# One, one, two, then four query units after each v0 unit, turns of y later, four cache copies ahead of blocked loads: an eight-core fp32 decoder step

## The chip, the cores and the metric

The kernel runs on all 8 cores of one Trainium2 chip, in one launch. The cores do not talk to each other: each computes its share of the prompt's tokens and one of the eight samples. The metric is the time of one execution on the device in microseconds, that of the slowest core, as the median of three runs.

## The reference, cut to what matters

Two layers. Layer 0 is a gated convolution module, layer 1 a dilated attention in three groups, each followed by a LayerNorm over `ALPHA * x + mixer(x)`. The change lies in the first projections of layer 1 and in the LayerNorm ahead of them:

```python
# layer 0:  fp = conv_mixer(...)
yp = layer_norm(ALPHA * yp + fp, norm_g[0], norm_b[0])       # y in the kernel
# layer 1 (dilated_attn_mixer):
h = jnp.einsum('btd,de->bte', x, w_in)                       # D -> (3*3+1)*E columns
qkv = h[..., :n_qkv].reshape(B, T, N_GROUPS, 3, N_HEADS, HEAD_DIM)
z = h[..., n_qkv:]
for g, (window, dil) in enumerate(GROUPS):                   # (128,1), (512,4), (2048,16)
    q, k, v = qkv[:, :, g, 0], qkv[:, :, g, 1], qkv[:, :, g, 2]
    new_kv.append(...)                                       # the last rows of old cache and new keys/values
    o, lse = dilated_group_attn(...)
y = jnp.einsum('bte,ed->btd', o * jax.nn.silu(z), w_out)
```

`new_kv` means that most of each sample's old cache (36 pieces of 480 KB and 8 of 504 KB on each core) is copied from one place in HBM to another. No computation needs these copies; they only have to be done by the end.

## The kernel before, in words

**Layout.** All is fp32, and each product is made of three matmuls on parts rounded to fp32r (`triple`, line 687: hi x hi, hi x lo, lo x hi). The weights come in 122 units of 128 x 1024 numbers (512 KB). Unit n goes through four stations: SP loads it into a landing slot (`load_unit`, line 522), ScalarE writes its rounded part `w_hi` (`hi`, line 1119), VectorE the rest `w_lo` (`lo`, line 1301), TensorE multiplies with both (`project`). `w_hi` and `w_lo` are rings of four: `hi(n)` waits until TensorE is done with unit n - 4. In layer 1 there are six landing slots, and the load of unit n waits until `lo(n - 6)` is done. In the texts the units of layer 1 are numbered from 0; slot r of the list is unit r (in the code `U_L1 + r`).

**Order of layer 1.** `STREAM` is a list written by hand of the units in the order in which TensorE takes them. An entry (b, half, u) is the quarter u of one half (512 columns) of projection b. Four entries make a step, such as ("v0", 0); a step accumulates in PSUM banks of its own and is taken out by VectorE (`take`) once its last unit is done. A unit of v0 holds 18 matmuls (three groups of tokens: 128, 128 and 72), a unit of q0, q1, q2 or z 6 (88 tokens), one of k0 24 shorter ones. Slots r0 to r15 alternate v0 and q0 (half 0, then half 1), r16 to r31 are q1 and q2, r32 to r39 alternate k0 and z.

**What follows a step.** `ENDED` gives the slot after a step's last one. There TensorE turns the tokens of a q step (`turn`, line 918: four transposes into bank 7), VectorE copies them out (`turn_take`, line 1580), and after the second half of a group `fill_queries` (line 1593) makes four small copies. `take` of a v0 step is three copies (line 1552) on VectorE, that of a q step one into `tok` (line 1565), which the turn waits for.

**Turns of y.** `YTURN_AT` names the slots after which TensorE turns the core's own tokens of y (`turn_y`, line 1026, four transposes into bank 7) and VectorE copies them to `y_tok` (line 1657). They wait for `y_own` (line 1541), the last thing that VectorE makes in the LayerNorm. `BANK7` chains all users of bank 7: each waits for the copy-out of the one before.

**Queues.** All loads, stores and copies are issued by SP in one order written by hand. An issue that waits holds up all behind it. `copy_next(n)` issues n cache copies (line 512). `COPY_LN` of them follow the loads of units 4 to 9 in the LayerNorm; `COPY1_AT` are the slots of layer 1 with one copy each; the rest goes out at the end. The loads of units 4 to 7 wait for `lo` of units 0 to 3, those of 8 and 9 (new slots) for nothing. `lo` of unit 3 is made inside the LayerNorm, after the first chunk of y.

**VectorE's order in slot r**: `lo` of unit r + 2, `take` of a step that ends at r, `y_take`, then `turn_take` and `fill_queries` of a step that ended at r - 1.

Of the kernel before, what the change touches and what calls it, by code (L numbers as in the profile page):

```python
# [28 lines left out]
KC = D // P  # L29
# [7 lines left out]
NG = 3  # L37
# [63 lines left out]
def alternate(heavy, light):  # L101
    return [x for pair in zip(heavy, light) for x in pair]


def whole(b, half):
    return [(b, half, u) for u in range(4)]


STREAM = alternate(whole("v0", 0), whole("q0", 0)) + alternate(whole("v0", 1), whole("q0", 1))
STREAM += [x for b in ("q1", "q2") for half in (0, 1) for x in whole(b, half)]  # L110
STREAM += alternate([("k0", j, 0) for j in range(4)], whole("z", 0))
STREAM += [x for b in ("k1", "k2", "v1", "v2") for x in whole(b, 0)]
STREAM += [("k0", j, 0) for j in range(4, KC)]
STREAM += [x for b in ("k1", "k2", "v1", "v2", "z") for x in whole(b, 1)]
SLOTS = len(STREAM)
ends = {x[:2]: r for r, x in enumerate(STREAM)}
STEPS = sorted(ends, key=lambda s: ends[s])
STEP = {s: i for i, s in enumerate(STEPS)}
# [8 lines left out]
def weight_row(n):  # L127
# [60 lines left out]
COPY_RUNS = 64  # L188
COPY_AT = {n: 1 + (n >= 12) for n in range(4, U_Z0)} | {n: 1 for n in range(U_Z0, U_OUT0)} \
    | {n: n % 2 for n in range(U_OUT0, U_L1)}  # L190
COPY1_AT = {5, 9, 55, 57, 59, 61, 70, 73, 76, 77, 78, 79, 80, 81}
COPY_LN = 2

YTURN_AT = {2: 0, 3: 1}
PIECE_AT = {r: t for t, r in enumerate((33, 35, 38, 42, 45, 49, 53))}
KEYS_AT = {r + 1: 1 for r in list(PIECE_AT)[:-2]}
OLD_TOP_AT = 53
# [14 lines left out]
def build(nc, d, o):  # L214
    with ExitStack() as ctx:
# [3 lines left out]
        def sem(name):  # L219
            return ctx.enter_context(nc.semaphore(name))  # L220
# [43 lines left out]
        with ExitStack() as lay1:  # L264
# [8 lines left out]
            v0 = sb("v0_sb", [P, len(WGROUPS), D], where=lay1)  # L273
# [90 lines left out]
        y_lo_done = sem("y_lo_done")  # L364
        own_done = sem("own_done")

        evac = sem("evac")
# [35 lines left out]
        yt_out = sem("yt_out")  # L403
# [33 lines left out]

        own_banks = {("v0", 0): (0, 1, 2), ("q0", 0): (3,), ("v0", 1): (4, 5, 6), ("q0", 1): (0,), ("z", 0): (6,)}  # L440
        rest = [s for s in STEPS if s not in own_banks]
        own_banks |= {s: (1 - i % 2,) for i, s in enumerate(rest)}
        before = {("q0", 1): ("v0", 0), rest[0]: ("v0", 0), rest[1]: ("q0", 1), ("z", 0): ("v0", 1)}
        before |= {s: rest[i] for i, s in enumerate(rest[2:])}

        def step_banks(s):
# [41 lines left out]

        users = [(r, 0, ("y", h), yt_out, h + 1) for r, h in YTURN_AT.items()]
        users += [(r, 1, ("spt", i), spt_out, i + 1) for r, i in SPT_AT.items()]  # L490
# [2 lines left out]
        users += [(r, 4, ("value", t), value_out, t + 1) for r, t in VALUE_AT.items()]  # L493
        users += [(r, 5, ("out", u), mid_done, u + 1) for r, u in OT_AT.items()]
        users.sort(key=lambda x: x[:2])
        BANK7 = {users[i][2]: users[i - 1][3:] for i in range(1, len(users))}


        @block.sync
        def _(sp):  # L500
            copies = iter(COPIES)

            def copy_next(count):
                for _ in range(count):
                    nxt = next(copies, None)
                    if nxt is None:
                        return
                    g, i = nxt
                    n = COPY_ROWS[g] * 2 * D
                    src = d[f"cache{g}"][0:1, NQ * 2 * D + i * n:NQ * 2 * D + (i + 1) * n]  # L510
                    dst = o[f"kept{g}"][0:1, i * n:(i + 1) * n]
                    sp.dma_start(dst.rearrange("a (r m) -> (a r) m", r=COPY_RUNS),
                                 src.rearrange("a (r m) -> (a r) m", r=COPY_RUNS)).then_inc(copied, 16)

            def load_unit(n):
                if n >= UNITS:
                    return
                if PREV[n] is not None:
                    wait_lo(sp, PREV[n])
                    if PREV[n] in STRIP_UNITS:  # L520
                        sp.wait_ge(unit_used, PREV[n] + 1)
                sp.dma_start(land(n), d["w_units"][weight_row(n)]).then_inc(w_landed[SLOT[n]], 16)
# [84 lines left out]
            load_tiles(1)  # L607
            load_unit(U_L1 + LAND + 1)
            sp.dma_start(mask_s[:, :], d["mask_s"]).then_inc(masks_in, 16)
            load_unit(U_L1 + LAND + 2)  # L610
            load_unit(U_L1 + LAND + 3)
            load_unit(U_L1 + LAND + 4)
            load_unit(U_L1 + LAND + 5)
            copy_next(COPY_LN)

            def store_step(s):

# [19 lines left out]
            for r in range(ALL):  # L637
# [3 lines left out]
                if r == GB_AT:  # L641

                    sp.wait_ge(tile_used, NPIECE)
                    for i, name in enumerate(("norm_g", "norm_b")):
                        sp.dma_start(tiles[0:NOS, i, 0:D], d[name].to_broadcast([NOS, D])).then_inc(gb_in, 16)
                if r in COPY1_AT:
                    copy_next(1)
# [32 lines left out]
        def _(pe):  # L680
# [168 lines left out]
            def project(r):  # L849

                n = U_L1 + r
                b, half, u = STREAM[r]
                outs = step_banks((b, half))
                wait_lo(pe, n)
                if u == 0 and (b, half) in before:
                    pe.wait_ge(evac, STEP[before[b, half]] + 1)
                if b == "k0":
                    for k in range(KC):
                        mm = triple(outs[0][:, 0:NWIN], n, k, y_hi[:, k, C_OWN:NY], y_lo[:, k, C_OWN:NY],
                                    k == 0, k == KC - 1)  # L860
                    mm.then_inc(unit_used, 1)
                    return
                for c in range(2):
                    k = 2 * u + c
                    if r < 8:
                        pe.wait_ge(y_lo_done, k + 1)
                    for (a, size), out in zip(rows(b), outs):
                        mm = triple(out[0:size, :], n, None, y_hi[:, k, a:a + size], y_lo[:, k, a:a + size],
                                    k == 0, k == KC - 1, slice(c * HALF, (c + 1) * HALF), True)
                if b in STRIPS:  # L870


                    if u == 0 and STRIP[(b, half)]:
                        pe.wait_ge(strip_out, STRIP[(b, half)])
                    elif u == 0:
                        pe.wait_ge(evac, STEP["q0", 0] + 1)
                    for c in range(2):
                        for e in range(2):
                            t = 2 * c + e
                            at = c * HALF + e * (HALF // 2)  # L880
                            mm = pe.matmul(B[3][32 * t:32 * t + 32, 0:HALF // 2], y_samp[:, 2 * u + c, :],  # L881
                                           land(n)[:, at:at + HALF // 2], start=u == 0, stop=u == 3)
                mm.then_inc(unit_used, 1)
# [136 lines left out]
            def turn_y(half):  # L1020

                pe.wait_ge(own_done, 2)
                if half:
                    pe.wait_ge(yt_out, 1)
                for c in range(4):
                    mm = pe.transpose(B[7][0:NOS, c * P:(c + 1) * P], y_own[:, 4 * half + c, :], ident[:, :])
                mm.then_inc(yt_done, 1)
# [45 lines left out]
            for r in range(ALL):  # L1073
                if r < SLOTS:
                    project(r)
                else:
                    project_out(r - SLOTS)
                if r in YTURN_AT:
                    turn_y(YTURN_AT[r])
                if r in SPT_AT:  # L1080
# [9 lines left out]
                if r in NEW_SCORE_AT:  # L1090
                    g = NEW_SCORE_AT[r]
# [862 lines left out]
```

## Time and profile before

| what | value |
|---|---|
| time, median of 3 runs | 486.77 us (486.58 to 486.90) |
| the profiled execution's own time | 486.05 us |
| its span on the slowest core (4) | 484.3 us |
| spans of the cores 0 to 7 | 480.0, 481.5, 483.3, 481.6, 484.3, 482.2, 480.7, 482.8 us |
| granted TensorE clock, means of the cores | 0.990 to 0.997 |
| busy on core 4: TensorE, VectorE, ScalarE, GpSimd | 97%, 75%, 42%, 1% |
| moved by the DMA queues | 121.6 MB, mean 251 GB/s |

How to read it: shares are of the span. TensorE's busy time counts matmuls whose ends are modelled and overlap the next one's start, so a short wait can hide in it; starts of rows are exact. All times of rows are on core 4 unless a group says otherwise, in us from the start of the span.

### The profile page before, as it was taken

To read this page: it belongs to the slowest core of one execution; us is meant where nothing else is said; L and a number is where in the kernel's file an instruction comes from. 1 tells how busy PE (TensorE), PEld (TensorE's weight loads), DVE (VectorE), ACT (ScalarE), POOL (GpSimd) and SP (SyncE) were. 2 spreads that over 40 slices of the span, in tenths; PEclk is the share of its full clock that TensorE was granted. 3 is DMA by queue.
4 is the path that set the end of the run, shared out by engine and by line. 5 is a ranking of instruction groups with operands and counts; after the bars stand their busy time and mean duration, and the time that the engine had idled before them with its cause. 6 is when DMAs were issued, how large, how long until landed. Compare 5 with 4: busy or idle time off the path is not lost.

```text
span 484.3 us, 9219 instructions; the slowest of 8 cores (480.0 to 484.3 us)
## 1 busy us (share of the span) xinstructions
PE 470.2 (97%) x3653; PEld 370.0 (76%) x3653; DVE 362.9 (75%) x717; ACT 201.9 (42%) x277; POOL 2.7 (1%) x12
## 2 busy tenths in 40 slices
PE   9999999999999999999999999999999999999993
PEld 8998888988889999986776558865568766666671
DVE  2799978999887976959564997576675565677886
ACT  3752012211327744538334554452652343344552
POOL 0000000000000000001000000000000000000000
PEclk9999999999999999979999999999999999999998
DMA  7999877989875989887988899988979699997991
GB/s 188 326 355 253 251 199 195 222 265 203 259 224 148 245 243 249 221 281 214 267 216 244 245 316 306 329 304 288 339 229 270 189 306 295 316 272 239 220 248 66
DMA packets 35406, 121.60 MB, mean 251 GB/s; under 512 B 6804, under 2 KB 10004, under 8 KB 32996
## 3 DMA queue, kind: packets, MB, share of 16 engines
q1 hardware_dynamic: 35364, 121.02, 86.3%
q8 instruction: 29, 0.48, 0.4%
q14 instruction: 13, 0.11, 0.1%
HBM read 106.20 MB, written 27.34 MB: 276 GB/s over the span
## 4 chain that ended last, share of the span: by engine, by line
PE 44%; DVE 7%; DMA 3%; issue 2%; ACT 2%; DVEq 0%; ACTq 0%
PE pair L687 26%; PE pair L881 4%; DMA landing<-w_units 3%; PE pair L989 2%; DVE w_lo L1301 2%; PE pair L1017 2%; PE pair L934 1%; PE pair L991 1%; PE pair L1000 1%; PE pair L952 1%; DVE res L1416 1%; ACT w_hi L1119 1%; PE pair L907 1%; PE pair L918 1%; DVE res L1411 1%
## 5 line engine op out<-in xcount | busy, mean ns | idle before, releaser
L1301 DVE TENSOR_TENSOR w_lo<-landing,w_hi 128x1024 fp32r<-128x1024 f32 (+2 forms) x124 | 146.0, 1184 | 25.1 <-ACT w_hi L1119 21.0
L1119 ACT ACTIVATE w_hi<-landing 128x1024 fp32r<-128x1024 f32 x118 | 123.6, 1054 | 89.5 <-PE pair L687 44.4
L687 PE MATMUL pair<-w_hi,y_hi 128*128 128x512 f32 (+2 forms) x176 | 73.7, 419 | 0.7 <-DVE w_lo L1301 0.6
L687 PE MATMUL pair<-w_hi,y_lo 128*128 128x512 f32 (+2 forms) x176 | 69.4, 394 | 0.0
L687 PE MATMUL pair<-w_lo,y_hi 128*128 128x512 f32 (+2 forms) x176 | 69.4, 394 | 0.0
L1366 DVE SCALAR_TENSOR_TENSOR acc<-u_in,vec_sb,acc 128x358 f32<-128x358 f32 (+1 forms) x160 | 57.4, 442 | 0.0
L695 PE MATMUL pair<-x_hi,w_hi 128*128 128x260 f32 x256 | 52.5, 286 | 1.0 <-DVE x_lo L1301 1.0
L695 PE MATMUL pair<-x_hi,w_lo 128*128 128x260 f32 x256 | 51.4, 282 | 0.0
L695 PE MATMUL pair<-x_lo,w_hi 128*128 128x260 f32 x256 | 51.4, 282 | 0.0
L687 PEld LDWEIGHTS pair<-w_hi,y_hi 128*128 128x128 f32 (+2 forms) x176 | 30.2, 172 | 19.9 <-issue 7.4
L687 PE MATMUL pair<-y_hi,w_hi 128*128 128x376 f32 (+1 forms) x128 | 42.5, 332 | 0.3 <-DVE w_lo L1301 0.3
L695 PEld LDWEIGHTS pair<-x_hi,w_hi 128*128 128x128 f32 x256 | 39.5, 188 | 2.9 <-issue 2.0
L687 PE MATMUL pair<-y_hi,w_lo 128*128 128x376 f32 (+1 forms) x128 | 41.3, 323 | 0.0
L687 PE MATMUL pair<-y_lo,w_hi 128*128 128x376 f32 (+1 forms) x128 | 41.3, 323 | 0.0
L695 PEld LDWEIGHTS pair<-x_hi,w_lo 128*128 128x128 f32 x256 | 39.5, 188 | 0.0
L695 PEld LDWEIGHTS pair<-x_lo,w_hi 128*128 128x128 f32 x256 | 39.3, 188 | 0.0
L687 PEld LDWEIGHTS pair<-w_lo,y_hi 128*128 128x128 f32 (+2 forms) x176 | 30.2, 171 | 10.7
L687 PEld LDWEIGHTS pair<-w_hi,y_lo 128*128 128x128 f32 (+2 forms) x176 | 30.3, 172 | 7.8
L711 PE MATMUL pair<-u_rep,bands 128*32 128x358 f32 (+1 forms) x640 | 32.9, 366 | 0.0
L1182 ACT ACTIVATE sg<-pair 128x520 f32<-128x520 f32 x8 | 4.8, 605 | 65.9 <-PE pair L695 65.9
L1233 ACT ACTIVATE probs<-probs,neg_top 80x584 f32<-80x584 f32 x16 | 12.5, 783 | 46.3 <-DVE neg_top L1621 46.3
L711 PEld LDWEIGHTS pair<-u_rep,bands 128*32 128x32 f32 x640 | 17.4, 117 | 14.9 <-issue 13.9
(201 smaller groups left out, 667.5 us busy)
## 6 DMA issues: line engine op xcount, KB each, us to landing
landing<-w_units SPq DMA_DIRECT2D x118, 512.0 KB, 7.2
kept<-cache SPq DMA_DIRECT2D x36, 480.0 KB, 8.5
u_rep<-u_in SPq DMA_DIRECT2D x32, 283.0 KB, 6.8
tiles<-k_pieces SPq DMA_DIRECT2D x6, 1024.0 KB, 9.3
tiles<-v_pieces SPq DMA_DIRECT2D x6, 1024.0 KB, 8.2
kept<-cache SPq DMA_DIRECT2D x8, 504.0 KB, 13.5
u_in<-xu SPq DMA_DIRECT2D x8, 290.0 KB, 8.3
res<-xy SPq DMA_DIRECT2D x1, 1536.0 KB, 14.4
```

The lines of the kernel that those rows point to most:

```text
L687: mm = pe.matmul(out, *ops, start=first and q == 0, stop=last and q == 2)
L695: mm = pe.matmul(out[:, a:a + NX // 2], w[:, s, w_at], x[:, k, a:a + NX // 2], start=k == 0 and q == 0, stop=k == KC - 1 and q == 2)
L711: mm = pe.matmul(conv_bank(j)[g * IB:(g + 1) * IB, at:at + size], bands[:, j % 2, g, m, :], u_rep[:, j % 2, g, x], start=m == 0 and at == ...
L881: mm = pe.matmul(B[3][32 * t:32 * t + 32, 0:HALF // 2], y_samp[:, 2 * u + c, :], land(n)[:, at:at + HALF // 2], start=u == 0, stop=u == 3)
L907: mm = pe.matmul(out[at:at + NQ, e * (HALF // 2):(e + 1) * (HALF // 2)], sel[:, e, :], strips[:, i % 2, :], start=True, stop=True)
L918: mm = pe.transpose(B[7][:, c * size:(c + 1) * size], tok[0:size, TOK[s], c * P:(c + 1) * P], ident[0:size, 0:size])
L989: pe.matmul(S[:, S_AT:512], qT[r, 0, j, 0:NOWN], kT0[r, j, :], start=True, stop=True)
L1017: mm = pe.matmul(o_cols(h), probsT[0:n, h % 2, at, :], v, start=at == 0, stop=at == NPT - 1)
L1119: act.activation(w_hi[:, n % RING, :], land(n), ACT.Copy).then_inc(hi_done, 1)
L1233: act.activation(probs[0:NOWN, h % 2, :], probs[0:NOWN, h % 2, :], ACT.Exp, scale=-1.0, bias=neg_top[0:NOWN, h:h + 1], accum_out=total[0:N ...
L1301: return dve.tensor_tensor(out, x, hi_.bitcast(F32), ALU.subtract)
L1366: dve.scalar_tensor_tensor(out=a, in0=x, scalar=scale, in1=a, op0=ALU.mult, op1=ALU.add).then_inc(tap, 1)
```

## The change

Three edits. First, the order of the 32 units at the head of layer 1: after the v0 units come one, one, two, and then four query units each, in the order q0, q1, q2. So the v0 units stand at r0, r2, r4, r7, r12, r17, r22 and r27; (q0,0) ends at r6, (v0,0) at r7, (q0,1) at r11, (q1,0) at r16, (q1,1) at r21, (q2,0) at r26, (v0,1) at r27 and (q2,1) at r31. From r32 the list is as before. PSUM banks and what each step waits for are set anew for this order. Second, the turns of y follow r8 and r9, not r2 and r3; the first user of bank 7 is now the turn of (q0,0), which waits for all of y. Third, four cache copies go out in the LayerNorm, ahead of the load of unit 6, where two went out behind the load of unit 9; the copies at r5 and r9 are gone.

```diff
-STREAM = alternate(whole("v0", 0), whole("q0", 0)) + alternate(whole("v0", 1), whole("q0", 1))
-STREAM += [x for b in ("q1", "q2") for half in (0, 1) for x in whole(b, half)]
+QUERIES = [x for b in ("q0", "q1", "q2") for half in (0, 1) for x in whole(b, half)]
+TAKES = (1, 1, 2, 4, 4, 4, 4, 4)
+STREAM = [x for i, v in enumerate(whole("v0", 0) + whole("v0", 1))
+          for x in (v, *QUERIES[sum(TAKES[:i]):sum(TAKES[:i + 1])])]
...
-COPY1_AT = {5, 9, 55, 57, 59, 61, 70, 73, 76, 77, 78, 79, 80, 81}
-COPY_LN = 2
+COPY1_AT = {55, 57, 59, 61, 70, 73, 76, 77, 78, 79, 80, 81}
+COPY_LN = 4
...
-YTURN_AT = {2: 0, 3: 1}
+YTURN_AT = {8: 0, 9: 1}
...
-        own_banks = {("v0", 0): (0, 1, 2), ("q0", 0): (3,), ("v0", 1): (4, 5, 6), ("q0", 1): (0,), ("z", 0): (6,)}
+        own_banks = {("v0", 0): (0, 1, 2), ("v0", 1): (5, 6, 0), ("z", 0): (6,)}
+        own_banks |= {(f"q{g}", half): (3 + half,) for g in range(NG) for half in range(2)}
...
-        before = {("q0", 1): ("v0", 0), rest[0]: ("v0", 0), rest[1]: ("q0", 1), ("z", 0): ("v0", 1)}
+        before = {("v0", 1): ("v0", 0), rest[0]: ("v0", 0), rest[1]: ("v0", 1), ("z", 0): ("v0", 1)}
+        before |= {(f"q{g}", half): (f"q{g - 1}", half) for g in range(1, NG) for half in range(2)}
...
-        BANK7 = {users[i][2]: users[i - 1][3:] for i in range(1, len(users))}
+        BANK7 = {users[0][2]: (y_lo_done, KC)} | {users[i][2]: users[i - 1][3:] for i in range(1, len(users))}
...
             sp.dma_start(mask_s[:, :], d["mask_s"]).then_inc(masks_in, 16)
+            copy_next(COPY_LN)
             load_unit(U_L1 + LAND + 2)
             load_unit(U_L1 + LAND + 3)
             load_unit(U_L1 + LAND + 4)
             load_unit(U_L1 + LAND + 5)
-            copy_next(COPY_LN)
...
                     elif u == 0:
-                        pe.wait_ge(evac, STEP["q0", 0] + 1)
+                        pe.wait_ge(evac, STEP["q2", 0] + 1)
...
                 pe.wait_ge(own_done, 2)
-                if half:
-                    pe.wait_ge(yt_out, 1)
+                pe.wait_ge(*BANK7["y", half])
```

## Rows read from the trace of the kernel before

**Rows 1.** The page, part 1: busy time of TensorE, share of the span, instructions.
```profile
PE 470.2 (97%) x3653; PEld 370.0 (76%) x3653; DVE 362.9 (75%) x717; ACT 201.9 (42%) x277; POOL 2.7 (1%) x12
```

**Rows 2.** The view of the cores: span and mean granted clock.
```profile
core 4: 484.3 us, clock 0.990
```

**Rows 3.** TensorE's timeline: start, length, line, operation, count, idle before and releaser.
```profile
228.16 0.39 PE L687 MATMUL pair<-w_lo,y_hi 128*72 128x512 f32 x1
228.60 0.64 PE L1026 MATMUL pair<-ident_sb,y_own 128*88 128x128 f32 x4
...
230.84 0.48 PE L687 MATMUL pair<-w_hi,y_hi 128*128 128x512 f32 x1
...
236.48 0.39 PE L687 MATMUL pair<-w_hi,y_hi 128*128 128x512 f32 x1
...
242.04 0.39 PE L687 MATMUL pair<-w_hi,y_hi 128*128 128x512 f32 x1
...
264.60 0.40 PE L687 MATMUL pair<-w_hi,y_hi 128*88 128x512 f32 x1
...
267.07 0.52 PE L918 MATMUL pair<-ident_sb,tok 88*128 88x88 f32 x4 [0.92 <-DVE tok L1565]
267.38 0.44 PE L687 MATMUL pair<-w_hi,y_hi 128*88 128x512 f32 x1
...
292.33 0.42 PE L687 MATMUL pair<-y_hi,w_hi 128*128 128x328 f32 x1 [0.26 <-DVE w_lo L1301]
...
295.98 0.47 PE L918 MATMUL pair<-ident_sb,tok 88*128 88x88 f32 x4
...
476.22 0.40 PE L687 MATMUL pair<-w_lo,mid_hi 128*88 128x512 f32 x1
```

**Rows 4.** TensorE's waits over the span: who for whom, us, times, longest.
```profile
PE pair L918 <- DVE tok L1565: 1.5, 2, 0.9
...
PE pair L975 <- ACT s_all L1260: 0.4, 1, 0.4
```

**Rows 5.** ScalarE's timeline, a wait for the landing of a unit.
```profile
275.94 1.06 ACT L1119 ACTIVATE w_hi<-landing 128x1024 fp32r<-128x1024 f32 x1 [2.50 <-DMA landing<-w_units]
```

**Rows 6.** Windows: length, engines' busy time (instructions), granted clock, DMA share, GB/s.
```profile
215.00:219.00 4.00, 4.00 (x21) 3.27 (x20) 3.53 (x7) 2.98 (x5) 0.00 (x0) 1.00 0.24 98
...
252.00:258.00 6.00, 6.00 (x28) 4.31 (x26) 2.45 (x2) 2.23 (x3) 0.00 (x0) 1.00 0.95 244
...
276.00:282.00 6.00, 5.33 (x25) 3.22 (x24) 4.74 (x6) 4.18 (x4) 0.00 (x0) 1.00 1.02 300
```

**Rows 7.** The page, part 6: DMA issues, count, KB each, median us to landing.
```profile
landing<-w_units SPq DMA_DIRECT2D x118, 512.0 KB, 7.2
kept<-cache SPq DMA_DIRECT2D x36, 480.0 KB, 8.5
```

**Rows 8.** VectorE's timeline in the head of layer 1.
```profile
228.47 1.22 DVE L1301 TENSOR_TENSOR w_lo<-landing,w_hi 128x1024 fp32r<-128x1024 f32 x1
...
240.85 1.88 DVE L1552 COPY v_sb<-pair 128x512 f32<-128x512 f32 x3 [3.19 <-PE pair L687]
242.65 1.21 DVE L1301 TENSOR_TENSOR w_lo<-landing,w_hi 128x1024 fp32r<-128x1024 f32 x1
243.78 0.68 DVE L1565 COPY tok<-pair 88x512 f32<-88x512 f32 x1
...
246.73 0.52 DVE L1580 COPY qT<-pair 128x352 f32<-128x352 f32 x1 [1.13 <-PE pair L918]
...
268.62 0.74 DVE L1593 COPY qz<-qT 64x32 f32<-64x32 f32 x4
```

**Rows 9.** SP's queue: the loads of units 6 to 9.
```profile
206.71 13.67 SPq L522 DMA_DIRECT2D landing<-w_units  x4
```

**Rows 10.** TensorE's timeline on core 2: the first turn of y and the turn after r32.
```profile
226.81 0.64 PE L1026 MATMUL pair<-ident_sb,y_own 128*88 128x128 f32 x4
...
294.50 0.47 PE L918 MATMUL pair<-ident_sb,tok 88*128 88x88 f32 x4
```

## The prediction

> **What bounds the kernel now.** I read the views in this order. The page first: TensorE is busy for 97% of the span [rows 1], so a change that leaves its matmuls alone can only win or lose the few us in which it waits. The change leaves them alone: the same 32 units run before the first k0 unit, in another order. Then the cores: the slowest is core 4 with 484.3 us and a granted clock of 0.99 [rows 2]; I read all else on it. Then the timeline of TensorE on core 4, from the first units of layer 1 to the end of the first k0 unit [rows 3], and the list of its waits [rows 4]. The matmul rows overlap (their ends are modelled), so I read lengths from one start to the next.
>
> A v0 unit (18 matmuls) followed by a q unit (6) takes 230.84 to 236.48 = 5.64 us with a restart in it; over longer stretches it is 5.57, so I take v0 4.18 and q 1.39. The turn of a query step costs 267.07 to 267.38 = 0.31, the first k0 unit 292.33 to 295.98 = 3.65. Now the stretch r16 to r31, sixteen q units in a row with four turns: 16 x 1.39 + 4 x 0.31 = 23.5 us of work, but it lasts from 264.60 to 292.33 = 27.7 us. So 4.2 us are lost there. The timeline marks 0.92 of it, at 267.07: the turn of (q0,1) waits for VectorE's copy of that step into tok, which stood behind the take of (v0,1) [rows 3, 4]. The rest is spread over small waits for w_lo; behind them ScalarE waits for the landing of the weights (2.50 us at 275.94) [rows 5], and while that lasts the DMA engines are full, share 1.02 at 300 GB/s [rows 6]. A unit is 512 KB; at 300 GB/s it takes 1.75 us, and q units eat one every 1.39. The alternating stretch ahead, a unit every 2.8 us, had filled all six landing slots and could not get further ahead.
>
> After the first k0 unit little is left to gain: on core 4 the last matmul starts at 476.22, 180.2 us after the turn at 295.98, and the longest wait of TensorE in it that the list names is the one of 0.4 us for s_all [rows 4].
>
> **The change, part by part.**
>
> *The new order.* r0 to r7 still hold four v0 and four q units; (q0,0) now ends at r6 and (v0,0) at r7. From r8 each v0 unit is followed by four q units. Per five units TensorE needs 4.18 + 4 x 1.39 + 0.31 = 10.05 us, so transfers need 5 x 0.524 MB / 10.05 = 261 GB/s against 377 in the old run of q units. For single units: the load of unit n goes out when w_lo of unit n - 6 is done, and TensorE waits if it has not landed 2.3 us (w_hi 1.06, w_lo 1.22) before r n. I replayed the order by hand from r7's end, 242.04 - 1.05 = 241.0 (the 1.05 is in the part on y): r8 to r11 with both turns of y end at 248.4, r12 (v0) at 252.6, r16 at 258.6, r17 (v0) at 262.8, r21 at 268.7. The tightest is unit 21: w_lo of 15 is done at 255.5, r21 starts at 267.3, so it has to land by 265.0: 9.5 us, where the median landing is 7.2 [rows 7]. So I take the landing waits as gone. The bank, evac and landing waits are rewritten for the order; each points at a step that ended at least a v0 unit earlier, cost 0. The turn of (q0,1) now comes after a v0 unit (r12), 4.2 us behind the step's end; VectorE needs 0.68 for tok plus 1.2 for the w_lo ahead of it: the 0.92 is gone too, and so it is for q1 and (q2,0).
>
> *What becomes late instead.* VectorE's take of a v0 half is three copies, 240.85 to 242.65 = 1.80 us [rows 8], and it starts when the last v0 unit ends. First place: r7. Behind the take stands turn_take of (q0,0), 0.44 (a 0.52 us copy, starts closer); the first turn of y (r8) needs it for bank 7. VectorE is there 1.80 + 0.44 + 0.1 for signals = 2.35 us after r7; TensorE, after the turn (0.31) and unit r8 (1.39), at 1.70. New wait 0.65. Then VectorE has w_lo of 10 (1.13 from start to start), y_take 0.6 (a copy of 88x512 like that into tok), w_lo of 11, y_take, w_lo of 12, w_lo of 13 and tok. w_lo of 10, 11, 12 are done at 244.5, 246.2, 248.0, and r10, r11, r12 start at 245.6, 247.0, 248.4: no wait, 0.4 us of cover at the least. Second place: r27. Take 1.80, turn_take of (q2,0) 0.44, w_lo of unit 30 1.22 = 3.5 us; TensorE wants r30 after 0.31 + 2 x 1.39 = 3.1. New wait 0.4. At r12 and r22 fill_queries (0.74) stands before w_lo of 15 and 25: 0.31 + 0.1 + 0.44 + 0.74 + 1.22 = 2.8 against 3.1, no wait, but only 0.3 to spare [rows 8]. Sum of new waits 1.05; bounds 0.4 (the two takes hidden, as VectorE's starts vary by a tenth here and there and one is just covered) and 2.5 (each of five periods short by 0.3 more, the size of the w_lo waits in rows 3).
>
> *Turns of y from r2, r3 to r8, r9.* TensorE is at 228.39 after r2 (last start 228.16 plus 0.23) and starts r4 at 230.84: 2.45 us, of which 1.39 are r3. The other 1.06 are two turns (0.85) and 0.21 of waiting for y_own. The work moves along, the 0.21 goes, since y_own is long done at r8. VectorE's two y_takes (1.2 us) leave the place where w_lo of 5 and 6 is made; those feed units behind a v0 unit, so nothing there was late and nothing is gained. w_lo of unit 4 (228.47 + 1.22 = 229.69 [rows 8]) is wanted at 229.8 then: 0, or 0.1 lost.
>
> *Copies.* Two of the 480 KB copies leave r5 and r9, and four instead of two go out in the LayerNorm, ahead of the load of unit 6 and of that of unit 7, which blocks SP until w_lo of unit 3. That row shows four loads drawn out over 13.67 us from 206.71 [rows 9]; from 215 to 219 the DMA engines stand at share 0.24 [rows 6]. All four copies, 1.97 MB, fill this hole: at 250 to 300 GB/s 6.6 to 7.9 us behind what is queued until 215, so done at 222 to 223. Units 7 to 9 (1.57 MB, out at 219 to 220.4) then land by 228 to 229.5; unit 7 is wanted by 236.8 - 2.4 = 234.4. Price 0, with 5 us of cover; without the cover it is the slow rival below. The two copies less around 235 to 258 free 3 us of DMA time where share was 0.95 at 244 GB/s [rows 6]; with the queue no longer the limit there I count 0.
>
> **Sum on core 4.** Old: 4.25 + 0.21 lost in this stretch. New: 1.05. Gain 3.4, of which I take off 0.1 for w_lo of unit 4: 3.3 us. The turn at 295.98 moves to 292.7 and the span from 484.3 to 481.0. Does the slowest core stay the slowest? On core 2 it is 226.81 to 294.50 = 67.69 us from the first turn of y to this turn [rows 10], core 4 needs 228.60 to 295.98 = 67.38: it loses as much in the same place, and gains as much. So the order of the cores stays. The profiled execution lasted 486.05, 1.75 above its span, and the median of the three runs is 486.77, 0.72 above that one. 481.0 + 1.75 + 0.72 = 483.5.
>
> **The rivals.**
>
> *A. The transfers still bind in part.* In 252 to 258 the engines were at share 0.95 with only 244 GB/s. If that is all they can give, a unit takes 2.15 us, five take 10.75 against 10.05, and over r8 to r31 (4.8 periods) 3.4 us come back, less some 1.5 that the slots carry which are full when the run begins (the landing margin of 9.5 - 7.2 = 2.3 us, less a reserve): gain 1.4, 485.4. For it: this row. Against: a copy and a store of v0 were in that stretch, and 300 GB/s are shown without them. The Trainium skill, "DMA: Bandwidth & Descriptors", section "Specifications", puts a core's limit at the HBM at about 358 GB/s; by that this rival would not exist, and a unit would take an estimated 1.46 us. The rows do not agree with so high a limit here (300 at share 1.02), so this rival keeps its chance.
>
> *B. The gain is given back later.* The store of (v0,1), 0.66 MB, moves from r15 to r28, close to the 1 MB key pieces from r34; DMA is full there too. At 300 GB/s it is 2.2 us of transfer; if all of it came out as waits, plus the new waits at their upper bound, 3.3 - 2.2 - 1.0 leaves 0.1: 486.6, no change. Against: TensorE now arrives there with full landing slots, where before it arrived starved.
>
> *C. Slower: the copies hold up the first units.* A copy lands in 8.5 us [rows 7]. If four of them were served one after another at that pace, 34 us from about 205 on (they are issued just where the load at 206.71 is now), unit 6 would land at 240, TensorE (r6 wants it at 235.4) would stand 240 + 2.4 - 235.4 = 7 us, and the net would be +3.7: 490.5. It decides from the point at which unit 7 lands later than 234.4. Against: units land within 7.2 us while copies are queued among them, so copies overlap. Also a delay half as long would already eat the gain.
>
> *D. The new waits stay near their lower bound* and other cores gain a little more: 482.6.
>
> **Chances.** Forecast 0.62 (its own range 482.9 to 484.5), A 0.18, B 0.08, C 0.05, D 0.07. About 0.2%, 1 us, is what can be told from no change in this kernel. Faster: forecast, D, A and a little of B, 0.88; within 0.2%: most of B and of small delays as in C, 0.08; slower 0.04. The range leaves out C and B and the far ends: 482.4 to 485.4.
>
> **What would show it.** Right: in the profile after, the first k0 unit ends 3 us or so earlier against the first unit of layer 1; ScalarE's waits for landing between r16 and r31 are gone and its waits for TensorE stand in their place; the turn of (q0,1) has no idle time before it; the first turn of y has some 0.65 us before it, waiting for qT. Wrong: w_lo waits of TensorE in every group of four q units (A), new ones after r32 (B), or idle time before r6 or r7 (C); a distance from the k0 turn to the last matmul other than 180.2.

## The result, and the profile after

The changed kernel takes 0.9957 of the time before (95% interval 0.9936 to 0.9978), measured against executions of the kernel before on the same chip; by the 486.77 us shown above that is 484.7 us, 2.1 us faster (1.1 to 3.1). (About half of the executions on this chip, of either kernel, had a lowered clock on one die and are left out here and below, so that no plain median is given.) A second measurement on another chip gave 0.994 (0.9925 to 0.9955), 2.9 us. The forecast of 483.5 us would have been a ratio of 0.9933. So it was faster, as forecast, and by less: the second interval holds the forecast, the first just misses it, and the mean of the two, 2.5 us, is a quarter short of 3.3. Single executions scatter as much as the change is worth: 485.0 to 488.2 us before and 483.3 to 486.5 after. The profiled one took 486.5, above the stated range of 482.4 to 485.4.

The view of the cores of the changed kernel (span, granted clock), and the page's rows for TensorE, ScalarE's `w_hi` (behind the last `|`: idle time before it, and what ended most of it) and the DMA issues. This page is that of the slowest core, here core 6:

```profile
core 4: 482.1 us, clock 0.990
...
core 6: 484.7 us, clock 0.985
...
PE 469.8 (97%) x3653; PEld 371.2 (77%) x3653; DVE 362.6 (75%) x717; ACT 202.0 (42%) x277; POOL 2.7 (1%) x12
...
L1122 ACT ACTIVATE w_hi<-landing 128x1024 fp32r<-128x1024 f32 x118 | 123.6, 1054 | 89.5 <-PE pair L691 50.7
...
landing<-w_units SPq DMA_DIRECT2D x118, 512.0 KB, 6.3
kept<-cache SPq DMA_DIRECT2D x36, 480.0 KB, 8.4
```

Core 4, on which all was reckoned, went from 484.3 [rows 2] to 482.1. But the slowest core is now core 6, with 484.7: by the two profiled executions alone nothing was gained. Weights land in 6.3 us in the median on core 6; on core 4 it is 6.9, where it was 7.2 [rows 7], and 6.3 to 7.5 over the cores, where it was 6.7 to 7.4. So the landing time hardly moved. Now TensorE on core 4 of the changed kernel, through the new order (lines stand 3 or 4 further down: `triple` 691, `turn` 922, `turn_y` 1029):

```profile
241.33 0.47 PE L922 MATMUL pair<-ident_sb,tok 88*128 88x88 f32 x4
...
244.00 0.61 PE L1029 MATMUL pair<-ident_sb,y_own 128*88 128x128 f32 x4 [0.81 <-DVE qT L1583]
...
253.23 0.47 PE L922 MATMUL pair<-ident_sb,tok 88*128 88x88 f32 x4
...
263.39 0.47 PE L922 MATMUL pair<-ident_sb,tok 88*128 88x88 f32 x4
...
283.58 0.47 PE L922 MATMUL pair<-ident_sb,tok 88*128 88x88 f32 x4
...
287.28 0.46 PE L691 MATMUL pair<-w_hi,y_hi 128*88 128x512 f32 x1 [0.46 <-DVE w_lo L1304]
...
290.13 0.31 PE L691 MATMUL pair<-y_hi,w_hi 128*128 128x328 f32 x1
```

What is to be seen: TensorE has two marked waits left between 220 and 290, and they stand where two new ones were forecast. The turn of (q0,1) at 253.23 has none, where it had 0.92 [rows 3]. The groups of five units follow each other in 10.16 and (263.39 to 283.58, two of them) 10.10 us on average; 10.05 had been reckoned. ScalarE's waits say the same: on core 4 those for a landing between 214 and 296 sum to 1.4 us in three, none after 238, where the old ones summed to 8.8 in twelve, 2.5 the longest [rows 5].

To compare cores and kernels I cut each core's TensorE timeline at three starts: N is from the first row-sum matmul (of two columns) of the LayerNorm ahead of layer 1 (L731, now L735) to the first v0 unit of layer 1; H from there to the turn behind r32; K from there to the last matmul. Means over the eight cores of the profiled execution, smallest and largest in brackets, in us:

| kernel (chips differ) | N | H | K |
|---|---|---|---|
| before, first profile | 10.6 (9.4-12.8) | 77.64 (76.95-78.64) | 180.6 |
| after, first profile | 12.4 (10.7-14.4) | 74.87 (74.74-74.98) | 180.3 |
| same_again | 12.5 (11.4-13.4) | 77.96 (77.04-78.85) | 181.0 |
| copies_only | 12.2 (10.3-13.4) | 77.78 (76.45-78.46) | 181.0 |
| order_and_y | 12.0 (9.7-14.7) | 74.99 (74.70-75.35) | 180.9 |
| y_at_9_11 | 12.1 (11.3-13.1) | 74.13 (74.04-74.27) | 180.7 |
| y_at_2_3 | 12.6 (11.3-14.8) | 74.75 (74.46-74.89) | 181.4 |
| stats_fill | 10.8 (9.8-11.7) | 74.66 (73.95-75.70) | 181.3 |
| v0_take_shared | 12.6 (11.1-14.7) | 73.53 (73.11-74.74) | 180.6 |
| fill_and_share | 11.7 (9.8-13.4) | 73.49 (73.11-74.24) | 181.3 |
| change_again | 10.8 (9.2-13.4) | 75.34 (74.69-77.00) | 180.6 |
| fq_late | 12.1 (10.8-13.4) | 73.92 (73.70-74.07) | 180.4 |
| all_copies_first | 11.0 (9.9-13.4) | 73.41 (73.11-74.21) | 180.6 |
| all_copies_last | 11.3 (9.8-13.3) | 73.37 (73.12-73.88) | 180.3 |

The edits act on H, and H is sharp: it falls by 2.8 us and in the first profile becomes nearly the same on all cores. The end of an execution hangs on the largest of eight sums, and N in it varies by 2 to 5 us between the cores of one execution. Each row is one execution.

### The profile page after: what moved, and what is told of

Same layout as the page of the kernel before. It is cut to its first block, busy times and chain, and to the rows that moved or that the text cites. A ratio compares the mean times of both kernels' runs of the same rounds, so it can differ in the third digit from the quotient of the medians.

```text
span 484.7 us, 9220 instructions; the slowest of 8 cores (478.7 to 484.7 us)
## 1 busy us (share of the span) xinstructions
PE 469.8 (97%) x3653; PEld 371.2 (77%) x3653; DVE 362.6 (75%) x717; ACT 202.0 (42%) x277; POOL 2.7 (1%) x12
## 4 chain that ended last, share of the span: by engine, by line
PE 51%; DVE 4%; issue 1%; ACT 1%; DVEq 0%; ACTq 0%
PE pair L691 32%; PE pair L885 4%; PE pair L993 2%; PE pair L1021 2%; PE pair L938 1%; PE pair L995 1%; PE pair L1004 1%; PE pair L956 1%; PE pair L761 1%; DVE w_lo L1304 1%; PE pair L922 1%; PE pair L911 1%; DVE v_sb L1555 1%; PE pair L754 1%; ACT w_hi L1122 0%
## 5 line engine op out<-in xcount | busy, mean ns | idle before, releaser
L1304 DVE TENSOR_TENSOR w_lo<-landing,w_hi 128x1024 fp32r<-128x1024 f32 (+2 forms) x124 | 145.1, 1183 | 16.8 <-ACT w_hi L1122 11.7
L691 PEld LDWEIGHTS pair<-w_lo,y_hi 128*128 128x128 f32 (+2 forms) x176 | 30.1, 171 | 10.7
L1236 ACT ACTIVATE probs<-probs,neg_top 80x584 f32<-80x584 f32 x16 | 12.5, 783 | 46.7 <-DVE neg_top L1624 46.7
```

Of the source, the lines that this page charges most:

```text
L691: mm = pe.matmul(out, *ops, start=first and q == 0, stop=last and q == 2)
L1236: act.activation(probs[0:NOWN, h % 2, :], probs[0:NOWN, h % 2, :], ACT.Exp, scale=-1.0, bias=neg_top[0:NOWN, h:h + 1], accum_out=total[0:N ...
L1304: return dve.tensor_tensor(out, x, hi_.bitcast(F32), ALU.subtract)
```

## The experiments

Each ratio is to the kernel before, run in the same session, with its 95% interval.

**same_again and copies_only.** The first leaves the kernel before as it is; the second has its order, with the copies of the change:

```diff
-COPY1_AT = {5, 9, 55, ...}
-COPY_LN = 2
+COPY1_AT = {55, ...}
+COPY_LN = 4
...
+            copy_next(COPY_LN)
             load_unit(U_L1 + LAND + 2)
...
-            copy_next(COPY_LN)
```

> The kernel before, unchanged, as a second sample of it. Three lengths are read on each of the 8 cores from TensorE's starts: N, from the first row-sum matmul of the second LayerNorm to the first v0 unit; H, from there to the turn after r32; K, from that turn to the last matmul. The first profile of before had N 9.4 to 12.8 (mean 10.6), H 76.9 to 78.6 (mean 77.6), K 180.2 to 181.3. Theory P (the copies lengthen the LayerNorm): N is again 10.6 in the mean. Theory Q (N is chance: when TensorE's granted clock falls to half and comes back differs from execution to execution): N may come out anywhere from 10 to 13 in the mean. Ratio to before 1.000 in both.

> The kernel before with the copy edit alone (four copies ahead of the load of unit 6, none at r5 and r9). Theory P: N as in the changed kernel, 12.4 in the mean, so the time is 1.0 to 1.8 us above that of before (ratio 1.002 to 1.004). Theory Q: N as in the sample of before of the same call, ratio 1.000. In both H falls little, by 0.3 to 1 us, since two copies less compete in r5 to r12 but the run of 16 q units stays.

Measured: 1.0013 (0.9994 to 1.0032) and 1.0002 (0.9977 to 1.0026). N is 12.5 us in the unchanged kernel and 12.2 with the copies ahead, so the longer LayerNorm of the first profile after is not the work of the copies: the first profile before was simply one with a short N. The copies as such move no time that the interval of about 0.25% (1.2 us) shows. H, which both theories had falling by 0.3 to 1 us, fell by 0.2 (77.96 to 77.78).

**order_and_y.** The change without its copies:

```diff
-COPY1_AT = {55, ...}
-COPY_LN = 4
+COPY1_AT = {5, 9, 55, ...}
+COPY_LN = 2
...
-            copy_next(COPY_LN)
             load_unit(U_L1 + LAND + 2)
...
+            copy_next(COPY_LN)
```

> The changed kernel without its copy edit: two copies behind the load of unit 9, one at r5 and one at r9, as before. Both theories: H 74.9 as in the changed kernel, with its waits of 0.81 at the first turn of y and 0.45 ahead of r30, or up to 0.5 more if the copy at r9 meets unit 15. Theory P: N back at 10.6 and so a time 2.7 us below before (ratio 0.9945), better than the change itself (0.9957). Theory Q: the same ratio as the whole change.

Measured: 0.9961 (0.9938 to 0.9984), H 74.99. That is the whole effect of the change within the intervals. What the moved copies do change is ScalarE: it waits again for landings behind r7, 4.1 to 12.2 us in all on each core, against 0 to 1.0 in the first profile of the change. TensorE waits no longer for that than in the change: the units rounded ahead cover it.

**y_at_9_11 and y_at_2_3.** The change with other places for the turns of y:

```diff
-YTURN_AT = {8: 0, 9: 1}
+YTURN_AT = {9: 0, 11: 1}     # y_at_9_11
+YTURN_AT = {2: 0, 3: 1}      # y_at_2_3
```

> The changed kernel with the turns of y after r9 and r11 in place of r8 and r9. If the wait of 0.81 is the turn of y standing behind VectorE's take of (v0,0) and the turn-out of (q0,0), as replayed, it goes: at r9 TensorE comes 3.1 us after r7, VectorE is free for it at 2.35. H 74.1 in place of 74.9, the 0.45 ahead of r30 stays; time 0.8 us below the changed kernel. The rival, that the wait only moves to r10 or r12 (w_lo of 12 late behind y_take), leaves H at 74.5 to 74.9.

> The changed kernel with the turns of y back after r2 and r3, and nothing else undone. Lengths as before: N (second LayerNorm's first row-sum matmul to the first v0 unit), H (from there to the turn after r32), K (from there to the last matmul). If the late turns of y cost 0.8 us at r8 and saved 0.2 at r2 as the replay has it, H is 74.3 here against 74.9 in the changed kernel and 74.1 with y at r9 and r11, and the ratio is 0.994. The rival, that late turns pay because w_lo of units 5 and 6 comes sooner, would make H longer than 74.9.

Measured: 0.9928 (0.9909 to 0.9947) with H 74.13 on nearly every core, and 0.9931 (0.9898 to 0.9964) with H 74.75. With the first turn of y one slot later and the second two, the first starts without a wait (core 4 of y_at_9_11), so the 0.8 us at 244.00 were due to its place:

```profile
245.22 0.60 PE L1029 MATMUL pair<-ident_sb,y_own 128*88 128x128 f32 x4
```

Left at r2 and r3 they cost about the same elsewhere, which I had not expected (I had 74.3): TensorE arrives earlier at r10, and there it stands. TensorE on core 1 of y_at_2_3:

```profile
241.86 0.47 PE L922 MATMUL pair<-ident_sb,tok 88*128 88x88 f32 x4
...
245.56 0.46 PE L691 MATMUL pair<-w_hi,y_hi 128*88 128x512 f32 x1 [0.45 <-DVE w_lo L1304]
```

By the ratios alone these two cannot be told from the change; H tells them apart. VectorE's work behind r7 (take, qT, `w_lo`) is late for whatever comes first; the turns of y help only as work for TensorE in front of the unit that needs it.

**stats_fill.** y_at_9_11 with four full-width matmuls, whose results nobody reads, in the LayerNorm:

```diff
+                for _ in range(STATS_FILL):      # 4
+                    pe.matmul(B[3][:, :], x_hi[:, 0, 0:P], x_hi[:, 1, 0:512], start=True, stop=True)
```

> The kernel with y at r9 and r11, and four filler matmuls of 512 columns in the second LayerNorm between the row sums and the wait for the last chunk; their results are not read. Theory Q (N is as long as TensorE's granted clock stays at half of full in the LayerNorm, after TensorE has waited and done only 2-column matmuls): the fillers put work into that wait of 0.3 to 1.2 us, the clock falls later or not, N comes down from 12.1 to about 10.5 in the mean, H stays 74.1, ratio 0.990. The rival (the fall is not set by that wait, or the fillers, 0.9 us at full clock, push the sums back on cores that wait less): N 12 or more, ratio 0.993 or more.

Measured: 0.9916 (0.989 to 0.9943), N 10.84, H 74.66 where 74.1 was expected. The ratio is not distinct from that of y_at_9_11 without fillers. What lengthens N is seen in the LayerNorm of the kernel before, first core 4 (N 12.80), then core 1 (N 9.41), and in stats_fill's core 6 (N 9.85); a row beginning with a range is a window, its columns the engines' busy time, granted clock, DMA share and GB/s:

```profile
205.71 0.72 PE L731 MATMUL pair<-ones_d,row_sum 128*128 128x2 f32 x6
207.19 0.83 PE L734 MATMUL pair<-ones_d,res 128*128 128x2 f32 x6 [0.76 <-DVE res L1502]
207.88 1.32 PE L738 MATMUL pair<-ones_d,sq_sum 128*128 128x2 f32 x6
...
211.62 2.91 PE L757 MATMUL pair<-x_hi 128*128 128x512 f32 x6
...
208.00:212.00 4.00, 4.00 (x20) 4.00 (x20) 0.96 (x4) 0.30 (x1) 0.00 (x0) 0.50 0.96 346
```

```profile
206.46 0.83 PE L734 MATMUL pair<-ones_d,res 128*128 128x2 f32 x6 [0.32 <-DVE res L1502]
207.15 0.81 PE L738 MATMUL pair<-ones_d,sq_sum 128*128 128x2 f32 x6
...
209.16 1.64 PE L757 MATMUL pair<-x_hi 128*128 128x512 f32 x6
...
208.00:212.00 4.00, 3.98 (x26) 3.34 (x26) 2.27 (x7) 0.30 (x1) 0.00 (x0) 1.00 0.97 321
```

```profile
206.28 1.17 PE L738 MATMUL pair<-x_hi 128*128 128x512 f32 x4
207.28 0.73 PE L741 MATMUL pair<-ones_d,res 128*128 128x2 f32 x6
...
208.00:212.00 4.00, 3.99 (x29) 3.40 (x29) 2.60 (x8) 0.30 (x1) 0.00 (x0) 1.00 1.01 311
```

On core 4 TensorE waits 0.76 us for VectorE and then has matmuls of two columns alone; the granted clock is 0.50 from 208 to 212, the 1.2 GHz level, and the same six matmuls of 512 columns take 2.91 us instead of 1.64. Core 1 waited 0.32 us and kept its clock. The lower clock goes with a long N in all fourteen profiles: every core with N under 10.45 us had a granted clock of 1.00 in the three windows of 4 us from 204 to 216, and every core with N over 10.45 us was below 0.9 in one of them. Core 6 of the changed kernel's first profile had 0.97, 0.50, 0.50 and 0.75 in the four windows from 204 to 220, and N 14.35. That gives 1.0 of the 2.6 us by which it ended behind core 4; another 1.3 it had lost before N, as its row sums began at 207.03 and core 4's at 205.72. The fillers seem to make a full clock likelier, not certain: 12 of 32 cores kept it in the four kernels with fillers (3 of 8 here), 7 of 80 in the ten profiles without, each kernel seen in one execution. And where it was kept, with N 9.8 to 9.9, H is 75.1 to 75.7 instead of 74: part is paid back. On these three cores, and on core 5, TensorE stands before r6 for 0.48 to 0.83 us; change_again shows why.

**v0_take_shared and fill_and_share.** y_at_9_11 with one of the three copies of a v0 take on ScalarE, without and with the fillers:

```diff
+                    act.wait_ge(unit_used, U_L1 + r + 1)
+                    act.activation(v0[:, 0, ...], step_banks(s)[0][:, :], ACT.Copy).then_inc(v_part, 1)
...
-                    for w, (_, n) in enumerate(WGROUPS):
+                    for w, (_, n) in list(enumerate(WGROUPS))[1:]:
+                        if w == len(WGROUPS) - 1:
+                            dve.wait_ge(v_part, half + 1)
```

> The kernel with y at r9 and r11, and one of the three copies that take a v0 half moved from VectorE to ScalarE. If the 0.45 ahead of r30 is w_lo of unit 30 behind VectorE's take (1.80) and turn-out (0.44), VectorE is 0.6 us sooner and it goes: H 73.7 in place of 74.1, N and K unchanged, ratio 0.992. The rival: ScalarE's copy delays w_hi of unit 31, or the signal between the engines costs as much, and H stays at 74.1 or grows.

> Both of the two edits on the kernel with y at r9 and r11. They touch different stretches, so they add up: N as in the run with the fillers (10.5 if they work), H 73.7, ratio 0.989; if the fillers do nothing, 0.992.

Measured: 0.9912 (0.9884 to 0.994), H 73.53, and 0.9903 (0.988 to 0.9926), H 73.49. The wait before r30 is gone on all cores, so VectorE's 1.88 us take was its cause. In fill_and_share N is 11.71, not the 10.5 expected: only one core of eight kept its clock.

**change_again and fq_late.** The change unaltered, and y_at_9_11 with the `fill_queries` of q0 and q1 four slots later:

```diff
-                    if ENDED[r][0][0] == "q" and ENDED[r][1]:
-                        fill_queries(int(ENDED[r][0][1]))
+                    if ENDED[r] == ("q2", 1):
+                        fill_queries(2)
+                if r - 4 in ENDED and ENDED[r - 4] in (("q0", 1), ("q1", 1)):
+                    fill_queries(int(ENDED[r - 4][0][1]))
```

> The changed kernel once more, unaltered, to narrow the ratio and to see which part of it belongs to the stretches of the cores and which to the slowest core. Theory Q (the run of sixteen query units loses its waits for weights on every core; the stretch of the LayerNorm varies from execution to execution, whatever the kernel): ratio 0.995 to 0.997; the stretch from the first v0 unit of layer 1 to the turn behind r32 takes 74.7 to 75.0 us on every core, the stretch before it 11.5 to 12.8 us in the mean of the cores, as before. Theory P (the four copies ahead of the loads lengthen the LayerNorm in this kernel): the stretch of the LayerNorm stays about 1.7 us longer in the mean than in the kernel before of the same call, and the ratio is 0.998 or more.

> The new order of units with the turns of y behind r9 and r11 (as y_at_9_11, where the stretch from the first v0 unit to the turn behind r32 was 74.13 us) and the fill_queries of q0 and q1 four units earlier on ScalarE's and SP's queues, the loads before the blocked ones. Theory that the two fill_queries each cost TensorE about 0.1 us (periods of 10.16 and 10.14 us against 10.05): the stretch is 73.9 to 74.0 us and the ratio 0.9925. Rival, that these 0.1 us belong to the units themselves: the stretch stays 74.1 and the ratio 0.993.

Measured: 0.994 (0.9925 to 0.9955) and 0.9927 (0.9908 to 0.9946). (The expectation of fq_late misnames its edit: what moves is VectorE's `fill_queries`, four slots later, as the diff shows; nothing moves on ScalarE or SP.) In fq_late the turns of core 4 follow at 10.05, 10.06 and 10.06 us, where in y_at_9_11 it is 10.15, 10.05 and 10.19, and H is 73.92 for 74.13, so each `fill_queries` had cost 0.1 us. The ratio does not separate the two. change_again brought the surprise. Its N is short on three cores (9.2 to 9.5), and two of them have an H of 75.9 and 77.0. Core 2 of change_again: TensorE, ScalarE, SP, then the transfers from 204 to 240 (KB each, median us to landing):

```profile
233.41 0.46 PE L691 MATMUL pair<-w_hi,y_hi 128*88 128x512 f32 x1 [1.14 <-DVE w_lo L1304]
...
235.38 0.51 PE L691 MATMUL pair<-w_hi,y_hi 128*128 128x512 f32 x1 [0.34 <-DVE w_lo L1304]
...
231.04 1.06 ACT L1122 ACTIVATE w_hi<-landing 128x1024 fp32r<-128x1024 f32 x1 [5.00 <-DMA landing<-w_units]
233.01 1.06 ACT L1122 ACTIVATE w_hi<-landing 128x1024 fp32r<-128x1024 f32 x1 [0.90 <-DMA landing<-w_units]
...
204.46 2.65 SPq L516 DMA_DIRECT2D kept<-cache  x4
207.15 10.43 SPq L526 DMA_DIRECT2D landing<-w_units  x4
...
kept<-cache SPq DMA_DIRECT2D x4, 480.0 KB, 18.9
```

TensorE stands before r6 and r7. Unit 6, issued at 207.15 right behind the four copies, lands at 231.04, 23.9 us later, and the copies take 18.9 us themselves: they do go beside each other, not one after another in steps of 8.5, but all of them and unit 6 land late. This is rival C at a quarter of the size I gave it. On core 5 the marked wait before r6 is 0.16 us. The waits before r6 in stats_fill are of the same kind; the longest, on its core 6:

```profile
233.44 0.46 PE L692 MATMUL pair<-w_hi,y_hi 128*88 128x512 f32 x1 [0.83 <-DVE w_lo L1307]
```

The late landing was there in the first profile too (core 4: copies 17.7 us, unit 6 22.0), hidden by a LayerNorm three or four us longer.

**all_copies_first and all_copies_last.** All improvements together, with the copies of the change, and with the copies where they were (the diff is between these two):

```diff
-COPY1_AT = {55, ...}
-COPY_LN = 4
+COPY1_AT = {5, 9, 55, ...}
+COPY_LN = 2
...
-            copy_next(COPY_LN)
             load_unit(U_L1 + LAND + 2)
...
+            copy_next(COPY_LN)
```

> All improvements together (turns of y behind r9 and r11, fill_queries of q0 and q1 four units later, one third of the v0 takes on ScalarE, four filler matmuls in the LayerNorm so that its clock stays up), with the four copies ahead of the loads of units 6 to 9, as in the change. Theory L (those copies delay units 6 and 7, which only shows on a core whose LayerNorm takes under about 10 us from its first row sum to the first v0 unit): on cores below 10 us TensorE waits for w_lo of r6 or r7 and the stretch up to the turn behind r32 is 75 us or more, on cores above 10.5 us it is 73.1 to 73.5 with no such wait. Ratio 0.989 to 0.991.

> The same, but the copies where they were before: two in the LayerNorm behind the loads of units 6 to 9, one at r5 and one at r9. Theory L: no wait for w_lo at r6 or r7 on any core, also where the LayerNorm takes under 10 us; the stretch is 73.1 to 73.6 us on all of them, the ratio 0.001 to 0.002 lower than that of all_copies_first (0.988 to 0.990). Rival M (short LayerNorms leave the units late by themselves, since the loads are issued at a fixed distance): the waits on the cores under 10 us are the same as in all_copies_first. Rival A (the two copies at r5 and r9 bring the landing waits back): waits for w_lo spread over r10 to r31 and a stretch over 74.5 us on most cores.

Measured: 0.9869 (0.9827 to 0.9911) and 0.9878 (0.9828 to 0.9929); medians 481.3 and 482.5 us. ScalarE, at the first weights of layer 1, on core 0 of all_copies_first (N 9.89) and on core 1 of all_copies_last (N 9.84):

```profile
229.61 1.06 ACT L1126 ACTIVATE w_hi<-landing 128x1024 fp32r<-128x1024 f32 x1 [3.65 <-DMA landing<-w_units]
```

```profile
223.96 3.89 ACT L1126 ACTIVATE w_hi<-landing 128x1024 fp32r<-128x1024 f32 x4
230.90 1.06 ACT L1126 ACTIVATE w_hi<-landing 128x1024 fp32r<-128x1024 f32 x1 [3.04 <-PE pair L693]
```

With the copies first, ScalarE waits for a landing on all eight cores there; with the copies last, on none, so rival M falls and the cause is the copies ahead of the loads (both their place and their number differ: four first, two last). The sizes missed: TensorE itself was reached only on cores 0 and 5 of all_copies_first, by 0.4 us and at r10, not at r6 or r7, and not at all on core 1 with its N of 9.86, and the times of the two kernels cannot be told apart. As for A in that expectation: ScalarE's landing waits are back behind r7 (5.6 to 10.8 us on each core with the copies last, 1.5 to 9.7 first), but they reach TensorE with 0.18 and 0.37 us on two cores alone, and H is 73.4 in both. Both kernels beat the kernel before, all_copies_first also the change on the same chip (484.7 us, intervals apart); the interval of all_copies_last just touches that of the change.

## Why the prediction was right or wrong, step by step

- **What is lost in the old head, and that the order wins it: right.** On core 4 H went from 77.47 to 74.74. Undoing the copies leaves the effect whole (order_and_y, H 74.99), and so does undoing the turns of y (y_at_2_3, 74.75), so it is the order.
- **Transfers no longer TensorE's limit: right, and rival A falls.** After r8 no landing wait is left on core 4. "Landing waits gone" holds for ScalarE in that profile alone (order_and_y has up to 12.2 us of them on one core, change_again up to 6.2), but the cover keeps them from TensorE. And the ceiling behind A was none: in 260 to 266 core 4 of the changed kernel moves 354 GB/s at share 0.99, where the row that I used for A had 244 at 0.95 [rows 6]:

```profile
260.00:266.00 6.00, 6.00 (x30) 4.26 (x29) 3.54 (x5) 2.27 (x3) 0.00 (x0) 1.00 0.99 354
```

  That is close to the 358 GB/s which the Trainium skill ("DMA: Bandwidth & Descriptors", section "Specifications") gives as a core's limit at the HBM. I had set it aside for a window of 300 at share 1.02; a full share is not a full rate.
- **New waits of 1.05: right places, the term mis-sized; 1.58 measured.** This is the step that failed in the sum of H. Forecast 0.65 + 0.40. VectorE on core 4 after:

```profile
241.54 1.88 DVE L1555 COPY v_sb<-pair 128x512 f32<-128x512 f32 x3 [2.38 <-PE pair L691]
243.34 0.51 DVE L1583 COPY qT<-pair 128x352 f32<-128x352 f32 x1
243.77 1.21 DVE L1304 TENSOR_TENSOR w_lo<-landing,w_hi 128x1024 fp32r<-128x1024 f32 x1
```

  r7 gives way to the turn at 241.33, the take starts 0.21 later (0.44 after the start of r7's last matmul, which lasts 0.40), qT ends at 243.85 and the turn of y starts at 244.00, again 0.15 later: 2.67 us where I had 2.35. I had allowed 0.1 us for both signals together, a figure from no row, and taken the start-to-start 0.44 of a copy whose end counts. By starts (243.04 would be the next slot) 0.96 us are lost; before r30, 285.97 to 287.28 less the usual 0.69, 0.62. Sum 1.58, 0.53 more than forecast.
- **`fill_queries`, "no wait, but only 0.3 to spare": wrong.** It costs 0.1 us at each of two places (fq_late). No wait is marked for it; only the period shows it, 10.16 for 10.05.
- These two make 0.7. Core 4 gained 77.47 - 74.74 = 2.73 in H against 3.3, 0.57 less; the 0.16 the other way lie in the other terms, and no run separates them. This shortfall is of the size of what the measured gain (2.1 and 2.9, mean 2.5) lacks.
- **Copies at price 0 with 5 us of cover: the price held in the first profile by luck, the working failed.** I had them done by 222 to 223 and unit 7 landed by 228. On core 4 the copies took 17.7 us from 205.35 and unit 6 landed at 230.1; from 220 to 228 the DMA engines are busy at share 0.88 with only 177 GB/s. I had priced the queue by bytes at the rate of weight loads. C's own deciding point held: unit 7 later than 234.4, which is 15.9 us behind the first v0 unit (218.51). On core 2 of change_again it landed at 233.01, 17.8 us behind that core's (215.22), 1.9 us too late, and that core's H is 77.00, 1.9 more than on cores 1 and 3 (75.19, 75.09). A short N alone does not do it: cores 1 and 5 both have 9.17, but unit 7 was 0.2 us too late on core 1 (H 75.19) and 0.4 on core 5 (75.92).
- **"So the order of the cores stays": wrong, and the step that failed for the single execution.** I took core 4's loss as that of the slowest core. Its N of 12.80 was the longest of the eight and its row sums began last (205.71), and it was slowest for that, not for its H (77.47, under the mean). N varies from execution to execution, whatever the kernel, so the slowest core changes: in the profiled pair core 4 gave 2.2 us and the slowest core nothing (484.3 to 484.7). Over many executions this step costs little: in the session of change_again the mean over the cores fell from 483.2 to 480.5, by 2.6 us, and the slowest core's from 485.9 to 482.9, by 3.0. What the change gives a core can depend on its N as well: with the copies first the cores of shortest N have the longest H, 75.9 and 77.0 in change_again, though not all of them. In the old kernel I see no such rule (N 9.51 with H 78.64, but N 9.41 with 77.19).
- **K of 180.2, rival B (given back later): B falls.** K is 180.22 to 180.43 on the cores of the first profile after. On other chips it is longer on single cores, up to 184.0 in fill_and_share, and in the kernel before as well (181.8 in same_again); on one other chip, which ran both orders, the means are 181.0 and 180.9 (same_again, order_and_y).
- **Turns of y worth 0.21: wrong.** As made they are worth nothing against r2 and r3 (74.87 and 74.75); moved to r9 and r11 they gain 0.74 us. The sum in the prediction had the numbers for it (2.35 against 1.70), and I did not try the next slot.
- **D (the lower bound of the waits): falls.** They came out above the forecast, inside its bounds of 0.4 to 2.5.

What stays open: why the queue with the copies in it moves so few bytes from 220 to 228 (177 GB/s at a share of 0.88; nothing here separates the copies' own pace from that of the other cores' transfers, or of the 916 KB mask issued ahead of them), and what decides which cores lose their clock in the LayerNorm: the marked waits don't sort them (core 7 of all_copies_last waited 0.19 us and fell to 0.66 and 0.50, core 7 of copies_only waited 1.21 and kept it). That the wait and the two-column matmuls bring the lower clock is therefore not shown; that the lower clock lengthens N is (2.91 against 1.64 us for the same six matmuls).

## What to carry to other kernels

Where a sparse stretch and a greedy one share a buffer of few slots, mix them so that each period asks for less than the queue gives. Then look behind each heavy copy-out for the first two users of the same engine, and put independent TensorE work there. Reckon a change on every core, cut at points where their work is the same: the slowest core's total mixes the part that you change with parts that chance draws. A cover of some us is only as good as the shortest stretch ahead of it: take it from the core where that stretch is shortest, not from the slowest core.

## What the runs showed of the hardware

- TensorE's granted clock fell for some us (to 0.50, the 1.2 GHz level, in the window shown) on 93 of 112 cores in a stretch in which it ran matmuls of two columns and, on most cores, had waited for VectorE, up to 1.5 us at once. N was 10.5 to 14.8 us there and 9.2 to 10.4 at the full clock. With four matmuls of 512 columns ahead of the wait 12 of 32 cores kept it, without them 7 of 80.
- The copy that waits for a step started 0.44 us after the start of the step's last matmul, 0.21 after TensorE's next start, and the matmul that waits for a copy 0.15 us after the copy's end (core 4 of the changed kernel, at 241.10 to 244.00); a copy's effect comes with its end, not with the next row's start.
- Four copies of 480 KB from memory to memory, issued in a row, took 17.7 and 18.9 us in the median on the two cores read, and the 512 KB load behind them 22.0 and 23.9; over the whole execution the medians are 8.4 for a copy and, by core, 6.3 to 7.5 for a load.
